# Token-row panels in pairs: half of the contraction each, 512 output columns per matmul

**Profiler page.** How to read it: one execution, slowest core, us unless ns; L and a number is a source line. 1 busy time by engine, 2 the same in 40 slices (tenths; PEclk the granted TensorE clock), 3 DMA queues, 4 the chain that set the end, 5 groups by cost and what they waited for, 6 DMA issues and landing times.

```text
span 1554.0 us, 23910 instructions
## 1 busy us (share of the span) xinstructions
PE 1499.8 (97%) x9958; PEld 1343.8 (86%) x9958; DVE 1171.7 (75%) x1387; ACT 763.9 (49%) x935; POOL 94.1 (6%) x66
## 2 busy tenths in 40 slices
PE   7999999999999999999998899999999989999988
PEld 6888899988888888888887888888899869899967
DVE  7878668756887788787676688787779676579774
ACT  5333456445433453334445543345565675564662
POOL 2000010011000010000100100001113001003100
PEclk9999999999999999999999999999999999999999
DMA  7555535214655555555441365554344315444302
GB/s 272 209 190 189 170 131 188 82 55 159 213 189 199 179 178 190 190 185 194 163 163 56 134 216 190 192 188 175 151 163 152 109 42 189 175 149 152 120 28 81
DMA packets 51888, 246.76 MB, mean 159 GB/s; under 512 B 4619, under 2 KB 5771, under 8 KB 27718
## 3 DMA queue, kind: packets, MB, share of 16 engines
q1 hardware_dynamic: 50662, 238.29, 43.8%
q0 software_dynamic: 1120, 6.96, 1.2%
HBM read 244.18 MB, written 1.05 MB: 158 GB/s over the span
## 4 chain that ended last, share of the span: by engine, by line
PE 76%; DVE 13%; ACT 7%; issue 3%; DMA 0%; SPq 0%; DVEq 0%; ACTq 0%; POOL 0%
PE ps L1109 20%; PE ps L1111 10%; PE ps L1060 9%; PE ps L1062 9%; PE ps L1061 9%; PE ps L1162 8%; PE ps L1317 4%; PE ps L1163 4%; DVE w_lo L1890 3%; ACT w_hi L1571 2%; DVE act_two L1998 1%; PE ps L1465 1%; ACT work L1784 1%; ACT act_two L1649 1%; PE ps L1454 1%
## 5 line engine op out<-in xcount | busy, mean ns | idle before, releaser
L1571 ACT ACTIVATE w_hi<-raw 128x2048 fp32r<-128x2048 f32 x186 | 355.2, 1914 | 396.6 <-PE ps L1111 276.6
L1890 DVE TENSOR_TENSOR w_lo<-raw,w_hi 128x2048 fp32r<-128x2048 f32 x186 | 432.4, 2331 | 139.1 <-ACT w_hi L1571 136.3
L1109 PE MATMUL ps<-act_two,w_hi 128*128 128x512 f32 x1408 | 445.1, 398 | 5.0 <-DVE w_lo L1890 2.4
L1060 PE MATMUL ps<-act_two,w_hi 128*128 128x256 f32 x1120 | 329.0, 294 | 9.9 <-DVE act_two L1998 5.3
L1111 PEld LDWEIGHTS ps<-act_two,w_lo 128*128 128x128 f32 x1408 | 265.6, 189 | 63.1
L1061 PE MATMUL ps<-act_two,w_hi 128*128 128x256 f32 x1120 | 316.7, 283 | 0.0
L1062 PE MATMUL ps<-act_two,w_lo 128*128 128x256 f32 x1120 | 316.7, 283 | 0.0
L1111 PE MATMUL ps<-act_two,w_lo 128*128 128x256 f32 x1408 | 277.5, 279 | 0.0
L1060 PEld LDWEIGHTS ps<-act_two,w_hi 128*128 128x128 f32 x1120 | 214.6, 192 | 17.0 <-issue 6.1
L1109 PEld LDWEIGHTS ps<-act_two,w_hi 128*128 128x128 f32 x1408 | 215.5, 190 | 8.0 <-DVE w_lo L1890 3.6
L1061 PEld LDWEIGHTS ps<-act_two,w_hi 128*128 128x128 f32 x1120 | 214.7, 192 | 4.4 <-issue 4.3
(11 more groups left out here) (286 smaller groups left out, 1995.5 us busy)
## 6 DMA issues: line engine op xcount, KB each, us to landing
raw<-panels SPq DMA_DIRECT2D x184, 1024.0 KB, 4.8
raw<-panels SPq DMA_DIRECT2D x80, 512.0 KB, 4.9
raw<-panels SPq DMA_DIRECT2D x8, 256.0 KB, 5.7
table<-tab POOLq DMA_DIRECT2D x1, 1472.0 KB, 9.4
table<-tab POOLq DMA_DIRECT2D x1, 1216.0 KB, 5.5
xn<-x_in SPq DMA_DIRECT2D x4, 256.0 KB, 4.9
work<-mem_in POOLq DMA_DIRECT2D x1, 1024.0 KB, 9.3
xn<-mem_in POOLq DMA_DIRECT2D x1, 1024.0 KB, 6.3
```

Of the source, the lines that this page charges most:

```text
L1060: pe.matmul(o, l[0], r[0], start=start, stop=False, skip_group_check=shared)
L1109: pe.matmul(grid(ps[:, bank + half], 2), w[half][0], act_two[:, slots[c]], start=c == 0, stop=False)
L1571: nc.scalar.activation(w_hi[:, s], raw[:, s], ACT.Copy).then_inc(panel_hi, 1)
L1890: tt(w_lo[:, s], raw[:, s], w_hi[:, s].bitcast(F32), ALU.subtract).then_inc(panel_lo, 1)
```

**Timings so far.**

| | before |
|---|---|
| time, median of 3 runs | 1557.71 us (1556.43 to 1557.83) |
| span of the profiled execution | 1554.0 us |
| that execution's busy time: TensorE | 1499.8 us (97%) |
| VectorE | 1171.7 us (75%) |
| ScalarE | 763.9 us (49%) |
| share of the chain that ended last: PE / DVE / ACT | 76% / 13% / 7% |
| HBM read | 244.18 MB, mean 158 GB/s over the span with the writes |
| granted clock of TensorE in 40 slices | 0.9 or more in each |

**Computes.**

```python
def swiglu(h, w_up, w_down):
    gate, up = jnp.split(h @ w_up, 2, axis=-1)
    return (jax.nn.silu(gate) * up) @ w_down

# mixer 0                                  # mixer 1
qkv, z, b, a, rq, rk, rv, rg = split(h @ w_in)    cq, ck, cv, dq, dk, dv = split(h @ w_in)
# second block, for l in 0, 1
proj = rms_norm(x, norm_g[l]) @ w_in[l]
q_a, k_a, v_a, q_h, f_h, i_h, q_m, z = jnp.split(proj, split_points, axis=-1)
k_m, v_m = jnp.split(rms_norm(mem, mem_norm_g[l]) @ w_mem_kv[l], 2, axis=-1)
x = x + (jnp.concatenate([o_a, o_h, o_m], axis=-1) * jax.nn.silu(z)) @ w_out[l]
```

**Modification.** The nine pairs of row panels are loaded otherwise: each of the two panels now has half of the contraction (4 of 8 blocks of 128) for all 512 columns of the pair. A load becomes two transfers of 512 KB with pieces of 1 KB in SBUF. A matmul moves 512 columns, and each half of the tokens has a PSUM bank to itself, the accumulation running on from the first panel of the pair to the second. So both banks are taken with the first panel of a pair, and both evacuations stand behind the second one in ScalarE's list; the one of the first 128 tokens waits for `wide_ready`, in the middle of the second panel. In layer l = 0 and 1 of the second block the evacuation of panel 2 of `mem` so stands behind the columns of `scaled(...)`, where it stood before them.

```diff
--- before.py
+++ after.py
@@ -208,7 +208,7 @@
 
 
     out, late = [], []
-    panels = panels[:-2] + [[x for x in p[:2] if x[1] in ("panel", "evacuate")] for p in panels[-2:]]
+    panels = panels[:-2] + [[x for x in p if x[1] in ("panel", "evacuate")] for p in panels[-2:]]
     for (_, _, args), *rest in panels:
         now = [half_split(s, 0) if s[1] in HALVED else s for s in rest]
         out += [[("pe", "half", (*args, 0)), *late], [("pe", "half", (*args, 1)), *now]]
@@ -246,6 +246,14 @@
 
 
 EVACUATED_BY_DVE = {("in0", k) for k in range(12)}
+
+
+WIDE = [("in0", 12), ("in1", 8), ("in1", 10), ("mem0", 2), ("in2_0", 4), ("in2_0", 18), ("mem1", 2), ("in2_1", 4), ("in2_1", 18)]
+
+
+def wide_of(name, k):
+
+    return next(((i, k - first) for i, (m, first) in enumerate(WIDE) if m == name and first <= k < first + 2), None)
 
 
 def late_splits_of(before):
@@ -304,7 +312,10 @@
         all_.append(out)
         n = BASE[name] + k
         out.append(("pe", "panel", (name, k)))
-        if not name.startswith("out"):
+        wide = wide_of(name, k)
+        if wide:
+            out += [("act", "evacuate", (name, k - 1)), ("act", "evacuate", (name, k))][:2 * wide[1]]
+        elif not name.startswith("out"):
             out.append(("dve" if (name, k) in EVACUATED_BY_DVE else "act", "evacuate", (name, k)))
         late = LATE.get(name, (0, 0))
         if n + SLOTS < PANELS and not late[0] <= n + SLOTS < late[1]:
@@ -404,7 +415,7 @@
     out = [[] for _ in range(16)]
     pair = lambda p, *steps: [(e, k, ((f"moba{l}", h),)) for e, k in steps for h in (2 * p, 2 * p + 1)]
     norm = lambda kind, *groups: [("pe" if kind == "cn_sum" else "dve" if kind == "cn_use" else "act", kind, ((f"sq{l}", g),)) for g in groups]
-    out[0] += pair(0, ("pe", "scores")) + [("act", "evacuate", (f"in2_{l}", 19))] + norm("cn_sq", 0, 1) + norm("cn_sum", 0, 1)
+    out[0] += pair(0, ("pe", "scores")) + [("act", "evacuate", (f"in2_{l}", 18)), ("act", "evacuate", (f"in2_{l}", 19))] + norm("cn_sq", 0, 1) + norm("cn_sum", 0, 1)
     for p in range(4):
         a, b, c = 2 * p, 2 * p + 1, 2 * p + 2
         out[a] += pair(p, ("dve", "mask_max"), ("act", "exp"))
@@ -544,8 +555,8 @@
         out += others[1]
         if not l:
             out += [("pe", "norm_sum", ("pre0",)), ("act", "rstd", ("pre0",))]
-        product, evacuate, *late = others[2]
-        out += [product] + scaled(f"pre{l}") + [evacuate] + late
+        product, *late = others[2]
+        out += [product] + scaled(f"pre{l}") + late
         square, total = [[(e, k, ((f"sk{l}", g),)) for g in (0, 1)] for e, k in (("act", "cn_sq"), ("pe", "cn_sum"))]
         beside = {0: square[:1], 1: total[:1] + square[1:], 2: total[1:] + [("dve", "f_abs", (l,))], 3: []}
         if l == 0:
@@ -739,6 +750,7 @@
         loaded = {n: sem(f"loaded_{n}") for n in loads}
         stored = sem("stored")
         bank_ready = sem("bank_ready")
+        wide_ready = sem("wide_ready")
 
 
 
@@ -829,7 +841,7 @@
         dest = {}
         for k in range(6):
             dest["in0", k] = (raw_qkv[:, 2 * k:2 * k + 2, 4:260], "cols", ACT.Copy)
-        rows = lambda r, k: r[:, :, UPW * k:UPW * (k + 1)]
+        rows = lambda r, k: r[:, k]
         blocks = lambda r, k: r[:, 2 * k:2 * k + 2]
         for k in range(2):
             dest["in0", 6 + k] = (blocks(z0, k), "cols", ACT.Copy)
@@ -866,7 +878,12 @@
 
         def loads_of(n):
 
-            return sum(2 if part_of(m)[0] in ("early", "late") else 1 for m in range(n % SLOTS, n + 1, SLOTS))
+            return sum(2 if part_of(m)[0] in ("early", "late") or wide_panel(m) else 1 for m in range(n % SLOTS, n + 1, SLOTS))
+
+        def wide_panel(n):
+
+            name = next(m for m, k in COUNTS if BASE[m] <= n < BASE[m] + k)
+            return wide_of(name, n - BASE[name])
 
         def gate_bank(f, i):
 
@@ -994,6 +1011,12 @@
                         to = raw[:, s, 1024 * m:1024 * m + 1024].rearrange("p (c d) -> p c d", c=2)
                         low = panels[b + 6 * i + 3 * m + 4].rearrange("p (c d) -> p c d", c=2)
                         sp.dma_start(to, low[:, :, a:a + D // 2]).then_inc(panel_loaded[s], 16)
+                elif wide_panel(n):
+                    part = wide_panel(n)[1]
+                    for m in range(2):
+                        to = raw[:, s].rearrange("p (c m d) -> p c m d", c=4, m=2)[:, :, m]
+                        of_ = panels[n - part + m].rearrange("p (c d) -> p c d", c=DC)[:, 4 * part:4 * part + 4]
+                        sp.dma_start(to, of_).then_inc(panel_loaded[s], 16)
                 else:
                     source = {"gate": b + 3 * i - 1 if i else b, "up": b + 3 * i if i else b + 1, "both": b + 3 * UPS - 1, None: n}[kind]
                     if b == BASE["out0"]:
@@ -1081,6 +1104,23 @@
                 for half in parts:
                     for c in range(DC):
                         ins = product(slot, bank, form, half, c, c == 0, False, slots)
+                if parts[-1] == 1:
+                    ins.then_inc(panel_used, 1)
+
+            def up_wide(slot, name, k, n, parts, slots):
+
+                pe.wait_ge(panel_lo, n + 1)
+                part = wide_of(name, k)[1]
+                for t in parts:
+                    if not part:
+                        e, *read = evac(name, k - 2 + t)
+                        pe.wait_ge(done[e], at(e, *read))
+                    for c in range(4):
+                        a = slots[4 * part + c]
+                        l = [act_hi[:, a, P * t:P * t + P], act_lo[:, a, P * t:P * t + P]]
+                        ins = three(ps[:, bank_of(name, k - part + t)], l, weight(slot, c, 0, 512, 512), part == 0 and c == 0, part == 1 and c == 3)
+                    if part and t == 0:
+                        ins.then_inc(wide_ready, 1)
                 if parts[-1] == 1:
                     ins.then_inc(panel_used, 1)
 
@@ -1229,6 +1269,9 @@
                     if (name, k) in (("in0", 0), ("in0", 1), ("in1", 0), ("in1", 1), ("mem0", 0), ("mem0", 1)):
                         pe.wait_ge(dve_done, at("dve", "residual", {"in0": "ffn0", "in1": "ffn2", "mem0": "ffn3"}[name], 2))
                     tag = {"in0": "mix0", "in1": "mix1", "in2_0": "pre0", "in2_1": "pre1"}.get(name, name)
+                    if wide_of(name, k):
+                        up_wide(n % SLOTS, name, k, n, parts, [slot_of(tag, i) for i in range(DC)])
+                        return
                     if k >= 2:
                         e, *read = evac(name, k - 2)
                         pe.wait_ge(done[e], at(e, *read))
@@ -1500,6 +1543,8 @@
                 _, v, o, full, *_ = atts[unit]
                 i = att_index[unit]
                 pe.wait_ge(act_done, at("act", "p_cols", unit))
+                if unit == ("dif", 0):
+                    pe.wait_ge(act_done, at("act", "evacuate", "in1", 9))
                 if unit in (("dil", 0), ("dil", 2)):
                     pe.wait_ge(act_done, at("act", "evacuate", "in1", 11))
                 if unit[0].startswith("moba") and unit[1] == 0:
@@ -1656,17 +1701,22 @@
 
             def evacuate(name, k):
                 to, form, func = dest[name, k]
-                act.wait_ge(panel_used, BASE[name] + k + 1)
+                wide = wide_of(name, k)
+                if wide and wide[1] == 0:
+                    act.wait_ge(wide_ready, wide[0] + 1)
+                else:
+                    act.wait_ge(panel_used, BASE[name] + k + 1)
                 if name.startswith("in2") and k >= 16:
 
                     act.wait_ge(dve_done, at("dve", "gap_f" if k < 18 else "q_level", int(name[4]), 7))
                 src = grid(ps[:, bank_of(name, k)], 2)
+                if wide:
+                    src = ps[:, bank_of(name, k)]
                 if form == "rows" and name in ("in0", "in1"):
 
                     act.wait_ge(dve_done, at("dve", "rstd_cols", "mix" + name[2]))
-                    for t in range(TILES):
-                        ins = nc.scalar.activation(to[:, t], src[:, t], func, scale=r_c[:, t:t + 1])
-                    ins.then_inc(act_done, 1)
+                    t = wide[1]
+                    nc.scalar.activation(to, src, func, scale=r_c[:, t:t + 1]).then_inc(act_done, 1)
                 else:
                     nc.scalar.activation(to, src, func).then_inc(act_done, 1)
```

**Forecast.** TensorE, busy for 97% of the span, was taken to bound the kernel. 1557.7 - 5.6 (matmuls) + 4.7 + 4.2 (panel 0 of in2) + 1 (mem0) + 2 (in1) + 3 (clock) = 1567 us; predicted 1566.5, range 1560.5 to 1571.5.

**Outcome.** Run time went up by 1.4%.

| | before | after |
|---|---|---|
| time, median of 4 runs each | 1557.07 us | 1578.07 us (1577.28 to 1579.02) |
| ratio | | 1.0138, 95% interval 1.0126 to 1.015 |
| span of the profiled execution | 1554.0 us | 1576.5 us (the execution itself 1578.44 us) |
| TensorE busy, matmuls | 1499.8 us, 9958 | 1502.4 us, 9526 |
| stretches at half of the full granted clock, between 100 us and the last 10 us | one, of 3.4 us | five, of 10.2, 3.4, 10.2, 6.8 and 3.4 us |

The change costs 21.0 us. The rows that answer to the earlier trace rows: twelve wide matmuls in the third panel of mem0, timeline of TensorE, kernel after.

A forecast was written before the change was run, and what follows sets the result against it.

The forecast's parts named there:

- A pair saves 0.62 us, nine pairs 5.6 us: Row panels: 48 matmuls of 512 columns (10.9 us) replace 96 of 256 (11.5 us) per pair, saving each matmul's gap.
- Panel 0 of in2 waits for the evacuation behind the columns, 4.7 us at layer 0 and 4.2 at layer 1, and 1 us because mem0's third panel waits for its second bank: Second block: panel 0 starts at about 1107.7 us in layer 0; mem0 needs evacuation 1 half a panel sooner, shifting columns.
- In in1, the second mixer, TensorE idles about 6 us, the rounds behind it lose waits of 3 to 4 us, so 2 us: At panel 10 of in1, evacuation 8 falls behind the next round's softmax; 2 us lost after later waits shrink.
- Three idle stretches may each lower the granted clock, 3 us in all: TensorE: idle stretches of 6 to 8 us may each be followed by a lower granted clock; 3 us counted.
- the list of places: Where the prediction counted new waits: panel 0 of in2 in both layers, the third mem0 panel, panel 10 of in1.
- The pieces of 1 KB should not matter: Row panel loads: no cost expected, since a load has more than a panel's time of slack.

**Why the kernel became slower, and where the prediction was short.**

The main cause of the measured 21.0 us is the place of the pairs' first evacuations in ScalarE's program order. The two PSUM banks of a pair are now taken until the middle and the end of its second panel, and the evacuation of the first tokens stands behind work that itself takes long: a round's softmax, a chain of vector steps, the columns of the next input. TensorE, busy for 97% of the span before, stood still for evacuations at six places for 29.8 us, where it had waited 0.2 us for them; at five of the six, 27.3 us, it was for a pair's first evacuation. Behind four of the waits it also worked at half clock for a while. With these instructions alone moved ahead, and the new loads, widths and banks kept, the kernel took 1555.6 us instead of 1578.1. With two evacuations of 0.6 us moved back in the kernel before, and nothing else, it took 1568.6 us instead of 1556.4. The new loads alone gave 1556.5 us, no difference.

The prediction was 1566.5 us (its own sum gives 1567.0), slower by 9 us, with a range of 1560.5 to 1571.5 us. The direction held, and late evacuations followed by a lower clock were its mechanism too; but it left out one of the places where that mechanism acts and took the clock's part too small, so the sum was less than half of what was measured. Step by step:

- "A pair saves 0.62 us, nine pairs 5.6 us": the price of one matmul nearly held (0.231 us wide against 0.227), the sum was somewhat large. Added up from start to start, without waits, the matmuls of the nine pairs take 108.1 us in the kernel before and 103.4 us wide, with the first evacuations put back to early places: 4.7 us saved. The saving is a small difference of two large times, so a few ns for each matmul count. With all waits for evacuations but one of 1.4 us removed the kernel took 3.2 us less than before (interval 1.1 to 4.0 us), which fits 4.7 less 1.4. In the changed kernel the saving is seen where TensorE doesn't wait afterwards (0.5 us in in0); in in1 and mem the pair ends earlier and the wait for ScalarE just begins earlier.
- "Panel 0 of in2 waits for the evacuation behind the columns, 4.7 us at layer 0 and 4.2 at layer 1, and 1 us because mem0's third panel waits for its second bank": the mechanism held. ScalarE's step for the last columns began at 1112.23 us where it had been at 1106.21, and 5.0 of these 6.0 us had come in earlier, so the third panel's wait did shift it by 1.0 us; panel 0 started 0.5 us behind the end of the columns.
- "In in1, the second mixer, TensorE idles about 6 us, the rounds behind it lose waits of 3 to 4 us, so 2 us": the wait was 7.1 us, and the waits of the two rounds behind it, 3.6 us together, are gone, as expected. But TensorE went through these rounds at half clock until 836 us. The in1 stretch lost 4.0 us with clock and saving in it, against 1.8 us in my sum (2 us, and 1 us of clock, less 1.2 us saved by its two pairs).
- "Three idle stretches may each lower the granted clock, 3 us in all": they did, and the term was too small. The clock was at half for 10.2, 10.2 and 6.8 us; of this 5.2, 6.1 and 3.3 us lie behind the end of the wait, where TensorE had work. With matmuls 0.21 us apart instead of 0.12 that is, as an estimate, 6 us instead of 3. At the two places of mem alone, filling the waits with matmuls so that the clock stayed up gave back 4.1 us. The Trainium skill, "TensorE: Matmul & The Clock Gate", section "HAM oscillation — how this bites in real kernels", tells of a matmul kernel in which each wait for DMA is followed by matmuls at the slower clock. The waits here are for evacuations; by the matmuls 0.21 us apart behind the wait and 0.12 us apart later on, the trace agrees.
- The step that failed, and the largest share of the shortfall: the list of places left out panel 6 of in2, and so put its wait at nothing. Its bank is freed by the first evacuation of the pair of panels 4 and 5, and this one, too, had moved behind a round of ScalarE's work. Before, it was done at 1373 us in layer 1, and panel 6 began at 1376.61 us without waiting for it; in the kernel after it began at 1398.42 us, and panel 6 waited. The wait was 2.0 us at layer 0 and 2.9 us at layer 1, there with 3.4 us of half clock behind, and cost 1.6 and 2.8 us, where I had counted a saving of 0.6 us each: 5.6 of the 13 us by which my sum was short of the difference of the spans. With the first evacuations in the woven mixers alone moved ahead, that of panels 4 and 5 of in2 among them, both waits were gone and the kernel took 1568.3 us instead of 1578.1. Of the other 7 us, about 3 arose at the two places of mem and 2 in in1, in part by the clock.
- "The pieces of 1 KB should not matter": right, 1556.5 us with the pieces alone.

This is what ScalarE does ahead of panel 6 in layer 1. In the kernel before the evacuation (L1671) stands early:

```profile
1372.39 0.58 ACT L1671 ACTIVATE work<-ps 128x512 f32<-128x512 f32 x1
```

In the kernel after the evacuations (L1721) come behind two steps on 1024 elements and two on 512, and in the meantime TensorE has nothing to do:

```profile
1395.04 1.06 ACT L1873 ACTIVATE work<-work 128x1024 f32<-128x1024 f32 x1 [0.67 <-DVE work L2302]
1396.13 1.15 ACT L1874 ACTIVATE work<-work,const 128x1024 f32<-128x1024 f32 x1
1397.19 0.67 ACT L1823 ACTIVATE pair<-ps,const 128x512 f32<-128x512 f32 x1
1397.89 0.63 ACT L1824 ACTIVATE pair<-pair 128x512 f32<-128x512 f32 x1
1398.42 1.07 ACT L1721 ACTIVATE work<-ps 128x512 f32<-128x512 f32 x2
```

The matmul that starts at 1399.06 us is released by the first of the two. The Trainium skill, "PSUM — Partial Sum Buffer", section "Engine vs sequencer instructions", has ScalarE's queue as strict first in, first out; the trace agrees, since TensorE had been through with the pair from 1396.1 us on (1399.06 less the wait of 2.93), 2.3 us before the copy began, and nothing went ahead of the steps before it.

Not of the change: 0.8 us of the difference arose in the feed-forward part between 900 and 1080 us. The kernel with the two late evacuations of mem and the added matmuls, whose program up to there is that of before, shows the same 0.8 us, and the one with the late evacuations alone shows none; so it differs from one execution to another.

What stays open: no run put back the evacuation before panel 6 by itself. Its 1.6 and 2.8 us come from the paired matmuls of the kernels before and after, and that the waits go with it was seen in kernels in which those of in1 were moved as well.

**What to carry to other kernels.**

When a change makes a buffer or a bank taken for longer, list every instruction that frees it, and read what stands ahead of each in the in-order list of the engine that frees it; a copy of 0.6 us behind a softmax cost 4 us, and behind a chain of columns 5 to 7 us. Do this for every place that the change touches, also those that look harmless. Add to a wait of TensorE the matmuls behind it that run at half clock, about half as much again here. And count a saving per matmul only in stretches that TensorE itself ends: where it waits for another engine afterwards, the wait just begins earlier.

**What the runs showed of the hardware.**

Useless matmuls made a kernel faster: 60 of them, of 512 columns, placed in two waits of 7.8 us, took the time from 1568.6 to 1564.5 us, because the granted clock stayed at 1.00 where it had been 0.50. And matmuls of 512 columns (0.227 us) are hardly cheaper than two of 256 (0.240 us), 5%, in this mix of weight loads and products. The Trainium skill, "Perfetto Trace Analysis", section "Matmuls", prefers larger matmuls to smaller ones where possible; the rows agree, by these 13 ns for each pair of matmuls.
